# Stick-breaking attention heads: queries on the partitions in place of keys, sums by scans in place of triangle products

## The chip, the cores and the metric

The kernel runs on one core of a Trainium2 chip. TensorE (PE) multiplies matrices and transposes, VectorE (DVE), ScalarE (ACT) and GpSimd (POOL) do the elementwise work, SyncE (SP) issues transfers. The metric is the device time of one execution in microseconds (us), lower is better; a program's time is the median of its runs.

## The reference, cut to what matters

The network has two blocks, each with attention, a gate or recurrence, and a mixture of experts. The change touches one part of the second block: stick-breaking attention of 8 heads with 64 dimensions, on 512 rows behind 16 meta rows.

```python
SB_HEAD_DIM = 64; SB_HEADS = 8; BLOCK = 128; N_META = 16; LEAD_PAD = BLOCK - N_META
def stick_breaking_attention(q, k, v):          # L = 640: 112 pad, 16 meta, 512 rows
    for blk in range(L // BLOCK):
        z = jnp.einsum('bhtd,bhsd->bhts', q[:, :, t0:t1], k[:, :, :t1]) * SB_HEAD_DIM ** -0.5
        valid = (s_pos < t_pos) & (s_pos >= LEAD_PAD)
        log_beta = jax.nn.log_sigmoid(z)
        log_keep = jnp.where(valid, jax.nn.log_sigmoid(-z), 0.0)
        log_tail = lax.cumsum(log_keep, axis=3, reverse=True) - log_keep
        w = jnp.where(valid, jnp.exp(log_beta + log_tail), 0.0)
        outs.append(jnp.einsum('bhts,bhsd->bhtd', w, v[:, :, :t1]))
```

Written with s(z) = log(1 + exp(z)) = max(z, 0) + log(1 + exp(-|z|)), the weight of a key is exp(z minus the sum of s over this key and all later valid keys). Beside it in the same stage stands HGRN2, a gated recurrence of 4 heads with 128 dimensions, which both kernels compute alike: per head 7 levels of scaled products (28 steps in all).

## The kernel before, in words

The 512 rows lie in 4 tiles of 128. The heads stage is a loop over turns and four places in a turn, written out on every engine alike; the order on an engine is that of its code, and engines meet at semaphores. Turn i begins the stick-breaking head i, and in turns 1 to 7 each place holds one of the 28 recurrence steps, step 4(i-1) + place. A step costs PE one product of four 128-column pieces (L2012), POOL two differences (L2982, L2984), ACT one Exp (L2294), DVE two products (L2745, L2750) and a masked read (L2768). Some steps have more: four transposes and a second product (L1887, L2005) at level 0, ACT's chunk exponentials `head_exps` (L2298 to L2305) and a state product (L2019) at level 2, the head's output (L1992, L1994; copied by ACT, L2309) at level 1 of the next head.

A stick-breaking head passes through the loop with the keys on the partitions:

- place 0 of turn h, PE: `scores`, five products of 512, 512, 384, 256 and 128 columns (L1961), 64 deep. DVE scales and masks them into a row buffer of 1792 columns (L2721, L2723, L2725).
- ACT: Abs, Exp (place 0; L2273, L2275) and Ln (place 1; L2280), each over 1792 columns. DVE adds max(z, 0) (L2738, place 2). POOL adds to each key block the blocks behind it (L2967, four instructions).
- turn h + 1, places 1 and 3, PE: `sums_behind`, nine products with triangles of ones (L1969, L1972), 3072 columns in all, so that each key has the sum over itself and all later keys. DVE subtracts them (L2734).
- turn h + 2, ACT: the Exp of the weights at place 0 (L2284). PE: `stick_out` at place 2, 14 products of 64 columns (L1982), copied by ACT (L2288).

Behind the turns the normed outputs of all heads are transposed (`mixed_turned`, L1887, in the order `TURN_ORDER`) and split by ACT and DVE into a high and a low part, and the out product reads them (L1727). The experts of block 2 come after that. Their weights are moved by transfers that SP issues into ring buffers; three of the ring buffers serve the heads stage, and SP waits for its last reads there.

## Time and profile before

| what | value |
|---|---|
| three runs | 1741.6, 1744.52, 1746.47 us; median 1744.52 us |
| profiled execution, its span | 1751.0 us, 1749.3 us |
| busy share of the span: PE, DVE, ACT, POOL | 91%, 47%, 19%, 14% |
| heads stage: first scores to out product | 1026.81 to 1192.58 us |
| turns 2 to 7 | 1060.64 to 1175.28 us, 19.1 us a turn |
| last turns and the end of the stage | 1175.28 to 1192.58 us |

The shares are means over stages that differ: after the stage the experts move 430 GB/s to the end, inside it hardly any. Turn i is counted from the start of its scores on PE. A timeline row gives the start, the time from the first start to the last end of a run of like instructions, the engine, line and operation, the shapes, and in square brackets the idle time before it with what ended it. An f32 product is two instructions in such a row (x28 for 14 products); neighbouring rows overlap by some 0.1 us since PE works ahead, so that costs are taken from start to start.

### The profile page before, as it was taken

The numbers are of one execution on the slowest core, as the hardware profiler recorded it, in microseconds if no ns is written. First come the engines' busy times: TensorE is split into PE (matmuls) and PEld (weight loads), VectorE is DVE, ScalarE is ACT, GpSimd is POOL, SyncE is SP. The second block draws the span as 40 slices with busy tenths as digits, with TensorE's granted clock in tenths as the row PEclk, the third lists the DMA queues.
The fourth block names the chain that finished last, engine by engine and source line by source line (L and its number), as shares of the span: only waits on it lengthen the run. The fifth ranks groups of instructions, "written<-read, shape, count | busy, mean of one in ns | idle before, by whom it ended". The sixth has DMA issues, their size and how long they took to land.

```text
span 1749.3 us, 18915 instructions
## 1 busy us (share of the span) xinstructions
PE 1599.1 (91%) x7674; PEld 1027.3 (59%) x7674; DVE 820.0 (47%) x1360; ACT 335.7 (19%) x574; POOL 240.2 (14%) x298
## 2 busy tenths in 40 slices
PE   7999999999999697788699979999699998999996
PEld 5688888877888332333488866778543333333332
DVE  6898645537374410111742358985533322323232
ACT  3422000027101110111311154541200000101011
POOL 1100003300000311100300024781120000000000
PEclk9999999999999899999799988999799999999998
DMA  5122222220237899999322200015899999999993
GB/s 202 49 96 97 74 97 94 97 81 16 101 140 287 331 380 425 428 427 395 156 96 86 90 19 1 1 49 222 312 341 430 430 429 427 430 430 429 430 430 164
DMA packets 52927, 403.26 MB, mean 231 GB/s; under 512 B 13648, under 2 KB 15056, under 8 KB 23776
## 3 DMA queue, kind: packets, MB, share of 16 engines
q1 hardware_dynamic: 45408, 389.34, 55.3%
q0 software_dynamic: 7424, 12.61, 2.1%
q8 instruction: 65, 1.06, 0.2%
q14 instruction: 30, 0.25, 0.0%
HBM read 397.69 MB, written 16.81 MB: 237 GB/s over the span
## 4 chain that ended last, share of the span: by engine, by line
PE 71%; DMA 16%; DVE 6%; issue 3%; ACT 3%; POOL 2%; SPq 0%; POOLq 0%; DVEq 0%; ACTq 0%
PE bank L1727 37%; PE bank L738 14%; DMA arena<-in_expert_in 6%; PE bank L753 6%; PE bank L717 2%; DMA ring<-in_expert_up 2%; DMA arena<-in_expert_up 2%; DMA arena<-in_expert_gate 2%; DMA ring<-in_expert_gate 2%; DMA arena<-in_expert_out 2%; PE bank L916 1%; PE bank L1719 1%; PE bank L718 1%; PE bank L1838 1%; PE bank L1854 1%
## 5 line engine op out<-in xcount | busy, mean ns | idle before, releaser
L738 PE MATMUL bank<-arena 128*64 128x512 f32 x960 | 276.0, 621 | 26.4 <-DMA arena<-in_expert_in 10.7
L738 PE MATMUL bank<-ring,arena 128*64 128x512 f32 x576 | 183.6, 621 | 9.0 <-DMA ring<-in_expert_in 4.7
L738 PEld LDWEIGHTS bank<-arena 128*64 128x64 f32 x960 | 84.1, 142 | 179.2 <-issue 176.7
L1122 DVE TENSOR_TENSOR resid<-resid,bank 128x512 f32<-128x512 f32 x120 | 80.7, 685 | 202.1 <-PE bank L718 202.1
L2411 DVE CAST ring_high<-ring 128x2048 fp32r<-128x2048 f32 x51 | 62.7, 1229 | 236.9 <-DMA ring<-in_stream_a 145.7
L2412 DVE TENSOR_TENSOR ring_low<-ring,ring_high 128x2048 fp32r<-128x2048 f32 x60 | 138.7, 2312 | 6.3 <-ACT ring_high L2083 4.3
L753 PE MATMUL bank<-arena 128*64 128x512 f32 x448 | 114.4, 595 | 13.8 <-DVE arena L1147 6.5
L1727 PE MATMUL bank<-ring_low,xn_high 128*128 128x512 f32 x288 | 113.0, 392 | 0.3 <-DVE ring_low L2412 0.3
L1727 PE MATMUL bank<-ring_high,xn_high 128*128 128x512 f32 x288 | 112.2, 390 | 0.0
L1727 PE MATMUL bank<-ring_high,xn_low 128*128 128x512 f32 x288 | 112.1, 389 | 0.0
L738 PEld LDWEIGHTS bank<-ring,arena 128*64 128x64 f32 x576 | 55.6, 142 | 66.7 <-issue 66.7
L1143 DVE TENSOR_TENSOR arena<-misc,bank 128x256 f32<-128x256 f32 (+1 forms) x32 | 17.6, 551 | 158.8 <-ACT misc L1028 135.6
L1229 POOL DMA_INDIRECT arena<-xn_rows,token_table x32 | 32.6, 1019 | 416.7 <-PE bank L916 379.6
L753 PE MATMUL bank<-ring,arena 128*64 128x512 f32 x288 | 78.6, 596 | 7.1 <-issue 3.7
L753 PEld LDWEIGHTS bank<-arena 128*64 128x64 f32 x448 | 39.4, 137 | 75.5 <-issue 73.1
L1727 PE MATMUL bank<-xn_low,ring_high 128*128 128x512 f32 x192 | 75.0, 391 | 2.4 <-DVE misc L2547 2.4
L1727 PE MATMUL bank<-xn_high,ring_high 128*128 128x512 f32 x192 | 74.8, 389 | 0.0
L1727 PE MATMUL bank<-xn_high,ring_low 128*128 128x512 f32 x192 | 74.7, 389 | 0.0
L1028 ACT ACTIVATE misc<-bank 128x256 f32<-128x256 f32 (+1 forms) x32 | 15.7, 490 | 294.5 <-PE bank L738 294.5
L1261 POOL TENSOR_SCALAR rstd<-ssq 128x1 f32<-128x1 f32 x25 | 11.0, 442 | 422.0 <-ACT arena L1351 258.9
L1114 DVE SCALAR_TENSOR_TENSOR y_low<-bank,gate_slot,y_high 128x512 fp32r<-128x512 f32 x32 | 24.0, 751 | 91.9 <-ACT y_high L1042 91.9
L717 PEld LDWEIGHTS bank<-y_high,spread 128*128 128x128 f32 x128 | 24.0, 187 | 71.9 <-issue 69.2
(393 smaller groups left out, 3052.9 us busy)
## 6 DMA issues: line engine op xcount, KB each, us to landing
ring<-in_stream_a SPq DMA_DIRECT2D x42, 1024.0 KB, 5.0
arena<-in_expert_gate SPq DMA_DIRECT2D x20, 2048.0 KB, 23.0
arena<-in_expert_in SPq DMA_DIRECT2D x18, 2048.0 KB, 33.8
arena<-in_expert_up SPq DMA_DIRECT2D x18, 2048.0 KB, 24.3
arena<-in_expert_down SPq DMA_DIRECT2D x18, 2048.0 KB, 24.5
ring<-in_expert_up SPq DMA_DIRECT2D x12, 2048.0 KB, 25.1
ring<-in_expert_down SPq DMA_DIRECT2D x12, 2048.0 KB, 24.7
ring<-in_expert_gate SPq DMA_DIRECT2D x12, 2048.0 KB, 24.2
```

Of the source, the lines that this page charges most:

```text
L717: nc.tensor.matmul(bank[bank_at][:, :], w, half_of(y_high[:, p % 2, :], half), start=first, stop=False)
L718: ins = nc.tensor.matmul(bank[bank_at][:, :], w, half_of(y_low[p % 2], half), start=False, stop=last)
L738: last = nc.tensor.matmul(h[side * SLOTS:(side + 1) * SLOTS, :], tokens[:, k, side * SLOTS:(side + 1) * SLOTS], w[:, k * 512:(k + 1) * 512 ...
L753: last = nc.tensor.matmul(bank[6 + n][side * SLOTS:(side + 1) * SLOTS, :], hidden[:, f, side * SLOTS:(side + 1) * SLOTS], w[:, f * D + n * ...
L916: last = nc.tensor.transpose(bank[k // 4][:, k % 4 * P:(k % 4 + 1) * P], m.xg[:, p % XG, k * P:(k + 1) * P], c("ident"))
L1114: V.scalar_tensor_tensor(half_of(y_low[p % 2], half), bank[6 + half][:, :], gate_slot[:, p:p + 1], half_of(y_high[:, p % 2, :], half).bitc ...
L1122: nc.vector.tensor_tensor(place, place, bank[bank_at][:, :], ALU.add).then_inc(m.moe_added, 1)
L1143: V.tensor_tensor(m.act[:, 0:m.width], m.sg[:, 0:m.width], up_of(m), ALU.mult).then_inc(m.act_ready, 1)
L1229: G.indirect_dma_start(m.xg[:, p % XG, :], None, m.xn_rows[:, :], bass.IndirectOffsetOnAxis(ap=m.token_table[:, p:p + 1], axis=0), bounds_ ...
L1727: ins = nc.tensor.matmul(b, left(k)[l_], right(k)[r_], start=(first and k == 0 and i == 0), stop=(last and k == KC // 2 - 1 and i == 2))
L2411: then(V.tensor_copy(hi, ring_raw[n % RING]))
L2412: V.tensor_tensor(lo, ring_raw[n % RING], hi.bitcast(F32), ALU.subtract).then_inc(weights_split, 1)
```

## The change

Queries come to stand on the partitions and keys along the rows. The score buffer has 1344 columns: four diagonal blocks of 128, then for each query tile the 16 meta keys and all earlier blocks (16, 144, 272, 400 columns). Only 16 of the 128 columns of the padded first key block are kept. The sum over later keys becomes eight reversed scans on DVE, of which the last four start from the diagonal block's result. POOL subtracts the sums from the scores in one instruction. PE transposes the exponents, ten blocks of 128 by 128 and four of 16 rows, into four PSUM units, ACT takes the Exp from there into `w_turned`, and `stick_out` reads it. The triangle products, DVE's subtraction and POOL's block sums go. A head runs through two turns in place of three, and there are 9 turns in place of 10. ACT copies two of the three score units and takes Relu in an instruction of its own. The four weight exponentials stand at place 2 behind the next head's Ln, `stick_out` at place 3 ahead of that place's step. The transposes of the normed heads 0, 1 and 2 move ahead, so that 7 and 3 are left for the end. Of the removed code the diff names the functions, whose bodies stand above.

```diff
-    put("strict", np.where(row < col, 0.0, NEG))
+    put("strict", np.where(col < row, 0.0, NEG))
...
+REST_W = [META + t * P for t in range(NT)]
+REST_AT = [SEQ + sum(REST_W[:t]) for t in range(NT)]
+STICK = SEQ + sum(REST_W)
+SCORE_UNITS = ((), (0, 1, 2), (3,))
+TURNED = 10 * P + SEQ
+TURNED_UNITS = (((0, 0), (0, 1), (0, 2), (0, 3)), ((1, 1), (1, 2), (1, 3), (3, 3)), ((2, 2), (2, 3)))
+TURNED_AT = {at: SEQ * n + P * j for n, unit in enumerate(TURNED_UNITS) for j, at in enumerate(unit)}
+META_AT = 10 * P
...
-TURNS = SBH + 2
+TURNS = SBH + 1
...
-TURN_ORDER = (4, 5, 6, 7, 0, 1, 2, 3)
+TURN_ORDER = (4, 5, 0, 1, 2, 6, 7, 3)
...
+                if n == first + 2 * len(STREAM2) - 2:
+                    sp.wait_ge(psum_filled2, U2.filled(("SO", SBH - 1)))
...
             def scores(h):
                 half = slice(SBD * (h % 2), SBD * (h % 2) + SBD)
...
-            def sums_behind(g, blocks):
...
+                def product(out, t, keys_):
+                    return nc.tensor.matmul(out, sbq[half, h // 2, t * P:(t + 1) * P], keys_, start=True, stop=True)
+                b = begin2(("Z", h, 0))
+                for t in range(NT):
+                    last_ = product(b[:, t * P:(t + 1) * P], t, sbk[half, h // 2, (t + 1) * P:(t + 2) * P])
+                end2(last_)
+                for j in (1, 2):
+                    b = begin2(("Z", h, j))
+                    for t in SCORE_UNITS[j]:
+                        a = REST_AT[t] - REST_AT[SCORE_UNITS[j][0]]
+                        last_ = product(b[:, a:a + REST_W[t]], t, sbk[half, h // 2, PAD:PAD + REST_W[t]])
                     end2(last_)
+            def exponents_turned(g):
+                pe.wait_ge(exponents_ready, g + 1)
+                e = zw[g % 2]
+                for j, unit in enumerate(TURNED_UNITS):
+                    b = begin2(("WT", g, j))
+                    for n, (s, t) in enumerate(unit):
+                        a = t * P if s == t else REST_AT[t] + META + s * P
+                        last_ = nc.tensor.transpose(b[:, n * P:(n + 1) * P], e[:, a:a + P], c("ident"))
+                    end2(last_)
+                b = begin2(("WT", g, 3))
+                for t in range(NT):
+                    last_ = nc.tensor.transpose(b[0:META, t * P:(t + 1) * P], e[:, REST_AT[t]:REST_AT[t] + META], c("ident"))
+                end2(last_)
             def stick_out(g):
...
+                wait_read2(pe, ("WT", g, 3))
                 b = begin2(("SO", g))
                 for t in range(NT):
...
+                    out_ = b[:, t * SBD:(t + 1) * SBD]
+                    for s in range(t + 1):
+                        a = TURNED_AT[s, t]
+                        nc.tensor.matmul(out_, w_turned[:, a:a + P], sbv[:, s + 1, g * SBD:(g + 1) * SBD],
+                                         start=(s == 0), stop=False)
+                    last_ = nc.tensor.matmul(out_, w_turned[0:META, META_AT + t * P:META_AT + (t + 1) * P],
+                                             sbv[0:META, 0, g * SBD:(g + 1) * SBD], start=False, stop=True)
...
-                    if sums_blocks(i, place):
-                        sums_behind(i - 1, sums_blocks(i, place))
-                    if place == 2 and i >= 2:
-                        stick_out(i - 2)
+                    if place == 3 and i >= 1:
+                        stick_out(i - 1)
                     if step_after(i, place) is not None:
                         step(step_after(i, place))
+                    if place == 1 and i >= 1:
+                        exponents_turned(i - 1)
...
+            def stick_scores(h):
+                if h >= 2:
+                    act.wait_ge(psum_filled2, U2.filled(("WT", h - 2, 3)))
+                for j in (1, 2):
+                    b, ts = unit2(("Z", h, j)), SCORE_UNITS[j]
+                    a, end = REST_AT[ts[0]], REST_AT[ts[-1]] + REST_W[ts[-1]]
+                    read2(A.activation(zw[h % 2][:, a:end], b[:, 0:end - a], ACT.Copy, scale=SBD ** -0.5))
             def stick_exp(h):
                 v = sps[h % 2]
...
+                wait_read2(act, ("Z", h, 0))
+                wait_read2(act, ("Z", h, 2))
+                A.activation(v, zw[h % 2], ACT.Abs).then_inc(act_step, 1)
                 act.wait_ge(act_step, 2 * h + 1)
                 A.activation(v, v, ACT.Exp, scale=-1.0).then_inc(act_step, 1)
             def stick_log(h):
                 v = sps[h % 2]
+                if h >= 1:
+                    act.wait_ge(sums_ready, h)
+                A.activation(above_zero, zw[h % 2], ACT.Relu).then_inc(log_ready, 1)
...
             def stick_weights(g):
...
+                for j, unit in enumerate(TURNED_UNITS):
+                    b, w = unit2(("WT", g, j)), P * len(unit)
+                    read2(A.activation(w_turned[:, SEQ * j:SEQ * j + w], b[:, 0:w], ACT.Exp))
+                b = unit2(("WT", g, 3))
+                read2(A.activation(w_turned[0:META, META_AT:META_AT + SEQ], b[0:META, :], ACT.Exp))
...
-                    if place == 0 and 2 <= i < SBH + 1:
-                        stick_weights(i - 2)
                     if place == 0 and i < SBH:
+                        stick_scores(i)
...
+                    if place == 2 and i >= 1:
+                        stick_weights(i - 1)
...
-            def stick_subtract(g, blocks):
...
-            def stick_logits(h):
...
+                if h >= 2:
+                    dve.wait_ge(psum_filled2, U2.filled(("WT", h - 2, 3)))
+                b = unit2(("Z", h, 0))
+                read2(V.scalar_tensor_tensor(zw[h % 2][:, 0:SEQ].rearrange("p (t s) -> p t s", s=P),
+                                             b[:, :].rearrange("p (t s) -> p t s", s=P), SBD ** -0.5,
+                                             c("strict")[:, None, :].broadcast_to([P, NT, P]), ALU.mult, ALU.add))
+            def sums_from_last(v, a, w, initial):
+                part = v[:, a:a + w][:, ::-1]
+                return V.tensor_tensor_scan(part, part, above_zero[:, a:a + w][:, ::-1], initial, ALU.add, ALU.add)
+            def stick_sums(h):
+                v = sps[h % 2]
+                dve.wait_ge(log_ready, 2 * h + 2)
+                for t in range(NT):
+                    ins = sums_from_last(v, t * P, P, 0.0)
+                then(ins)
+                for t in range(NT):
+                    ins = sums_from_last(v, REST_AT[t], REST_W[t], v[:, t * P:t * P + 1])
+                ins.then_inc(sums_ready, 1)
...
+                    if place == 2 and i < SBH:
+                        stick_sums(i)
...
-            def sums_of_blocks(g):
...
+            def exponents(g):
+                pool.wait_ge(sums_ready, g + 1)
+                G.tensor_tensor(zw[g % 2], zw[g % 2], sps[g % 2], ALU.subtract).then_inc(exponents_ready, 1)
...
+                    if place == 3 and i < SBH:
+                        exponents(i)
```

In turn 7, PE's rows of before, from the scores to the step of place 2 (L1961 scores, L2012 steps, L1969 and L1972 triangle products, L1982 `stick_out`):

```order
L1961 MATMUL bank<-arena 128x512 x2
L1961 MATMUL bank<-arena 128x384
L1961 MATMUL bank<-arena 128x256
L1961 MATMUL bank<-arena 128x128
L2012 MATMUL bank<-resid 128x128 x4
L1969 MATMUL bank<-ring,cst 128x512
L1972 MATMUL bank<-ring,cst 128x512
L1969 MATMUL bank<-ring,cst 128x512
L1972 MATMUL bank<-ring,cst 128x384
L2012 MATMUL bank<-resid 128x128 x4
L1982 MATMUL bank<-arena 128x64 x14
L2012 MATMUL bank<-resid 128x128 x4
```

And PE's rows of the changed kernel for the whole of turn 7 (L1963 scores, L2029 steps, L1983 and L1987 transposes of the exponents, L1997 and L1999 `stick_out`):

```order
L1963 MATMUL bank<-arena 128x128 x4
L1963 MATMUL bank<-arena 128x16
L1963 MATMUL bank<-arena 128x144
L1963 MATMUL bank<-arena 128x272
L1963 MATMUL bank<-arena 128x400
L2029 MATMUL bank<-resid 128x128 x8
L1983 MATMUL bank<-cst,arena 128x128 x10
L1987 MATMUL bank<-cst,arena 16x128 x4
L2029 MATMUL bank<-resid 128x128 x4
...
L1997 MATMUL bank<-arena,ring 128x64 x4
L1999 MATMUL bank<-arena,ring 128x64
L2029 MATMUL bank<-resid,arena 128x128 x4
```

The triangle products are gone, 14 transposes stand behind the step of place 1, and `stick_out`, which now belongs to the head one turn back, stands between the steps of places 2 and 3.

On ACT, turn 7 of before (L2284 weights of head 5, L2273 Abs, L2275 Exp and L2280 Ln of head 7, L2288 the copy of `stick_out`, L2294 the steps):

```order
L2284 ACTIVATE arena<-arena 128x1792
L2273 ACTIVATE misc<-arena 128x1792
L2275 ACTIVATE misc<-misc 128x1792
L2294 ACTIVATE resid<-resid 128x512
L2280 ACTIVATE misc<-misc 128x1792
L2294 ACTIVATE resid<-resid 128x256
L2288 COPY arena<-bank 128x4x64
```

And turn 7 of the changed kernel (L2294 score copies, L2300 Abs, L2302 Exp, L2308 Relu, L2310 Ln of head 7, L2315 and L2317 weights of head 6, L2321 the copy of `stick_out`, L2327 the steps):

```order
L2294 ACTIVATE arena<-bank 128x432
L2294 ACTIVATE arena<-bank 128x400
L2300 ACTIVATE misc<-arena 128x1344
L2302 ACTIVATE misc<-misc 128x1344
L2327 ACTIVATE resid<-resid 128x512
L2308 ACTIVATE arena<-arena 128x1344
L2310 ACTIVATE misc<-misc 128x1344
L2327 ACTIVATE resid<-resid 128x256
L2315 ACTIVATE ring<-bank 128x512 x2
L2315 ACTIVATE ring<-bank 128x256
L2317 ACTIVATE ring<-bank 16x512
L2321 COPY arena<-bank 128x4x64
```

The weights, which stood ahead of the next head's chain, stand behind all of it: behind copies, Abs, Exp, Relu and Ln of the turn.

## Rows read from the trace of the kernel before

**Rows 1.** Windows: us; PE, PEld, DVE, ACT, POOL busy; PE clock; DMA share; GB/s

```profile
1060.64:1175.28 114.64, 110.43 (x637) 85.69 (x637) 102.48 (x198) 59.88 (x71) 78.81 (x98) 0.96 0.01 2
1175.28:1192.58 17.30, 16.56 (x118) 14.05 (x118) 10.72 (x20) 8.36 (x12) 12.12 (x18) 1.00 0.62 240
```

**Rows 2.** Timeline of PE: starts of turn 2, of turn 8 and of the out product

```profile
1060.64 3.31 PE L1961 MATMUL bank<-arena 64*128 64x512 f32 x10
1175.28 0.63 PE L1887 MATMUL bank<-cst,arena 128*128 128x128 f32 x4 [0.25 <-DVE arena L2734]
1192.58 0.50 PE L1727 MATMUL bank<-ring_low,state_high 128*128 128x512 f32 x1 [0.52 <-DVE state_low L2810]
```

**Rows 3.** Timeline of PE, from turn 5 and turn 6

```profile
1128.18 1.02 PE L1969 MATMUL bank<-ring,cst 128*128 128x512 f32 x2
...
1131.40 1.05 PE L2012 MATMUL bank<-resid 128*128 128x128 f32 x8
1132.30 3.24 PE L1982 MATMUL bank<-arena 128*128 128x64 f32 x28
1135.37 1.13 PE L2012 MATMUL bank<-resid 128*128 128x128 f32 x8
...
1147.30 0.60 PE L1887 MATMUL bank<-cst,ring 128*128 128x128 f32 x4
1147.73 1.06 PE L2005 MATMUL bank<-arena 128*128 128x128 f32 x8
```

**Rows 4.** Timeline of ACT, turn 6

```profile
1146.97 1.68 ACT L2273 ACTIVATE ring<-arena 128x1792 f32<-128x1792 f32 x1
1148.68 1.70 ACT L2275 ACTIVATE ring<-ring 128x1792 f32<-128x1792 f32 x1
1150.29 0.61 ACT L2294 ACTIVATE resid<-resid 128x512 f32<-128x512 f32 x1
1150.81 1.68 ACT L2280 ACTIVATE ring<-ring 128x1792 f32<-128x1792 f32 x1
1152.39 0.56 ACT L2316 COPY ring<-bank 128x512 f32<-128x512 f32 x1
1152.86 0.63 ACT L2294 ACTIVATE resid<-resid 128x512 f32<-128x512 f32 x1
```

**Rows 5.** Timeline of PE: two waits, the second in the heads stage

```profile
790.61 8.78 PE L738 MATMUL bank<-arena 128*64 128x512 f32 x32 [4.18 <-DMA arena<-in_expert_in]
...
1079.91 1.13 PE L2012 MATMUL bank<-resid 128*128 128x128 f32 x8 [2.04 <-DVE resid L2768]
```

**Rows 6.** Windows behind these waits

```profile
790.61:799.39 8.78, 8.78 (x33) 3.21 (x34) 0.00 (x0) 0.00 (x0) 0.00 (x0) 0.81 1.01 426
1081.00:1091.00 10.00, 10.00 (x28) 6.90 (x28) 8.02 (x19) 5.45 (x4) 3.73 (x6) 0.50 0.00 1
1091.50:1095.00 3.50, 3.50 (x14) 1.93 (x13) 1.00 (x2) 2.90 (x5) 0.00 (x0) 1.00 0.00 0
```

**Rows 7.** Timeline of PE around a shorter wait, first block's experts

```profile
707.25 5.33 PE L738 MATMUL bank<-arena 128*64 128x512 f32 x23 [1.75 <-DMA arena<-in_expert_in]
```

**Rows 8.** Window behind it

```profile
707.00:711.00 4.00, 3.75 (x18) 1.61 (x20) 0.00 (x0) 0.00 (x0) 1.01 (x1) 1.00 1.08 454
```

**Rows 9.** Timeline of DVE

```profile
1045.87 3.63 DVE L2702 TENSOR_TENSOR_SCAN arena<-cst,arena 128x128 f32<-128x128 f32 x5
...
1056.12 2.02 DVE L2738 SCALAR_TENSOR_TENSOR misc<-arena,misc 128x1792 f32<-128x1792 f32 x1
...
1090.12 1.69 DVE L2702 TENSOR_TENSOR_SCAN arena<-cst,arena 128x128 f32<-128x128 f32 x5
```

**Rows 10.** Timeline of POOL

```profile
1056.21 2.41 POOL L2984 TENSOR_TENSOR resid<-arena 128x256 f32<-128x256 f32 x1
...
1097.66 0.61 POOL L2984 TENSOR_TENSOR resid<-arena 128x256 f32<-128x256 f32 x1
```

More of the change, by code:

```diff
@@ L233, in first_block_units @@
     return u
-FIRST_T = [max(s, 1) - 1 for s in range(NT2)]
-STICK_W = [SEQ - P * f for f in FIRST_T]
-STICK_AT = [sum(STICK_W[:s]) for s in range(NT2)]
-STICK = sum(STICK_W)
+REST_W = [META + t * P for t in range(NT)]
[6 more added lines that the diff above has]
+META_AT = 10 * P
 STICK_BANKS, STATE_BANKS = (0, 1, 2, 3, 4), (5, 6, 7)
@@ L246 @@
 STEPS = HGH * LEVELS
-TURNS = SBH + 2
+TURNS = SBH + 1
 PRODUCTS_AFTER = (6, 13, 17)
 assert STEPS == PLACES * (SBH - 1)
-def sums_blocks(i, place):
-    if not 1 <= i < SBH + 1:
-        return ()
-    return {1: range(NT2), 3: ()}.get(place, ()) if i == SBH else {1: (0, 1), 3: (2, 3, 4)}.get(place, ())
 def step_after(i, place):
@@ L280, in norm_orders @@
                     sums.append(("state", h - 1))
-            if place == 3 and 2 <= i < SBH + 1:
+            if place == 0 and i >= 2:
                 squares.append(("stick", i - 2))
@@ L284, in norm_orders @@
                 sums.append(("state", HGH - 1))
-            if place == 1 and 3 <= i < SBH + 2:
-                sums.append(("stick", i - 3))
+            if place == 1 and i >= 2:
+                sums.append(("stick", i - 2))
     return squares, sums
@@ L303, in normed_order @@
                 rows.append(("state", n // LEVELS - 1))
-            if place == 2 and i >= 3:
-                rows.append(("stick", i - 3))
+            if place == 2 and i >= 2:
+                rows.append(("stick", i - 2))
     return rows
@@ L354, in second_block_units @@
             if place == 0 and i < SBH:
-                for s in range(NT2):
-                    u.add(("Z", i, s), "dve", STICK_BANKS)
-            for s in sums_blocks(i, place):
-                u.add(("R", i - 1, s), "dve", STICK_BANKS)
-            if place == 2 and i >= 2:
-                u.add(("SO", i - 2), "act", STICK_BANKS)
-            if (i, place) == (SBH, 2):
-                u.add(("mT", 6), "dve", LATE_BANKS)
+                for j in range(3):
+                    u.add(("Z", i, j), "act" if j else "dve", STICK_BANKS)
+            if place == 3 and i >= 1:
+                u.add(("SO", i - 1), "act", STICK_BANKS)
             n = step_after(i, place)
@@ L365, in second_block_units @@
                 step(n)
+            if place == 1 and i >= 1:
+                for j in range(4):
+                    u.add(("WT", i - 1, j), "act", STICK_BANKS)
             if (i, place) == (SBH, 0):
@@ L369, in second_block_units @@
                 u.add(("HO", HGH - 1), "act_state", STATE_BANKS)
-    for k in TURN_ORDER[3:]:
+                for k in (0, 1):
+                    u.add(("mT", k), "dve", LATE_BANKS)
+            if (i, place) == (SBH, 2):
+                for k in (2, 6):
+                    u.add(("mT", k), "dve", LATE_BANKS)
+    for k in (7, 3):
         u.add(("mT", k), "dve", LATE_BANKS)
@@ L1542, in build @@
                         part("state_low", arena_place, base2 + 5120 + HALF_TILE, [KC // 2, SEQ])))
-        zw = [at(arena, i * STICK, [STICK]) for i in range(3)]
+        zw = [at(arena, i * STICK, [STICK]) for i in (2, 3)]
+        above_zero = at(arena, STICK, [STICK])
+        w_turned = at(ring[1], 0, [TURNED])
         sps = [at(ring[0], 0, [STICK]), at(misc, 1024, [STICK])]
@@ L1729, in half_product, with tile_product @@
                 return ins
-            def tile_product(n, pieces, left, right, begin, end, ready=None, behind=None):
+            def tile_product(n, pieces, left, right, begin, end, ready=None, behind=None, rows=lambda i: P):
                 units = [key for key, _, _ in pieces]
@@ L1745, in tile_product @@
                         ends = part == 1 and key not in units[i + 1:]
-                        ins = half_product(banks[key][:, lo:hi], lambda k: left(w, part, i, k),
+                        ins = half_product(banks[key][0:rows(i), lo:hi], lambda k: left(w, part, i, k),
                                            lambda k: right(w, part, i, k), starts, ends)
@@ L2344, in _ @@
                         head_copy(HGH - 1)
-                    if (i, place) == (SBH, 1):
-                        stick_weights(SBH - 1)
-                    if place == 2 and i >= 2:
-                        stick_copy(i - 2)
+                        mixed_high(0)
+                        mixed_high(1)
+                    if place == 2 and i >= 1:
+                        stick_weights(i - 1)
                     if (i, place) == (SBH, 2):
+                        mixed_high(2)
                         mixed_high(6)
+                    if place == 3 and i >= 1:
+                        stick_copy(i - 1)
                     if n is not None:
                         state_copies(n)
-            for k in TURN_ORDER[3:]:
-                mixed_high(k)
+            mixed_high(7)
+            mixed_high(3)
             m = moes[1]
```

113 lines of the change are left out of this document (29 added, 84 removed).

## The prediction

> **What bounds the kernel now.** I read the windows first. Turns 2 to 7 take 114.64 us, PE is busy for 110.43 of them, DVE for 102.48, POOL for 78.81 and ACT for 59.88 [rows 1]. So PE sets the pace of this stage, DVE is close behind, and ACT has half of its time free. The end, from the first transpose of turn 8 to the out product, takes 17.30 us, PE again busy for nearly all of it [rows 1, 2]. The timeline of PE says what a turn is made of, in starts to starts [rows 3]: the first four triangle products, 1920 columns, take 1131.40 - 1128.18 = 3.22 us, so all 3072 columns of a head 5.15; a step's product 0.90; `stick_out` 3.07; four transposes 0.43, or 0.11 each. The five score products take 3.2 [rows 2]. Per turn that is 3.2 + 4 x 0.90 + 5.15 + 3.07 = 15.0. The recurrence's extras (transposes, second, state and output products) come in these six turns to 12.1 us at the same prices and don't change. The rest of the 114.64 is PE's few waits and a stretch of about 10 us at half clock in turn 3 [rows 6].
>
> What the stage gains or loses I carry to the end of the program one to one. Moved data rises only in the last window, to a DMA share of 0.62 [rows 1], when the ring buffers of the heads come free; so the experts' transfers start when this stage lets them, and SP's new wait for the last `stick_out` stands ahead of a single further load, while the first half of the out product still has its weights to work on. I cost it at nothing; without that cover it is the length of a wait of one or two us.
>
> **The change part by part.** *PE.* Scores go from 1792 to 1344 columns: 3.2 becomes 2.4. The triangle products go: -5.15. Fourteen transposes at 0.11 come: +1.6 (the trace has none of 16 rows, so 1.1, if those cost nothing, to 1.6). `stick_out` keeps its 14 products: 3.07. The sum is 2.4 + 3.6 + 1.6 + 3.07 = 10.7 a turn, 64.2 in six, with the extras 76.3. By PE alone turns 2 to 7 would lose over 35 us. That is not what I expect, since PE now waits for ACT in each turn.
>
> *ACT.* An Abs over 1792 takes 1.71 to the next start where the next needs its result, Ln 1.58 where it doesn't, and an instruction over 512 columns 0.52, from PSUM 0.47 [rows 4]. By size 1344 columns cost 1.28 and 1.19. I lay out a turn from the start of its scores: the second score unit can be read at 1.95 (944 of 1344 columns of the 2.4, and a handover that I estimate at 0.3) and the third at 2.75; the two copies, near the 0.47 for 512 columns, end at 3.15, Abs at 4.4, Exp at 5.7, a step's Exp at 6.2, Relu at 7.45, Ln at 8.7, a step's Exp at 9.2. Only then come the four weight exponentials, 1.75 and a handover: 11.1. They need only the transposes, which PE has done at 2.4 + 1.8 + 1.6 = 5.8 or a little later with extras; they stand behind the whole chain of the next head. PE is through with the step of place 2 at 6.7 and stands before `stick_out` until 11.1: a new wait of 3 to 5 us in each turn (less where extras fill it). Queued behind it on PE are `stick_out` (to 14.2), the step of place 3 (15.1) and the next turn's scores, for which ACT waits in turn: the loop closes at 15.2 us. It is ACT's chain and not PE's work that bounds. Extras on that loop are `head_exps` in turns 3 and 5 and copies in 3 and 6 (2.3 + 1.8 + 0.5 on ACT) and PE's extras at place 3 of turns 2, 4 and 6 (1.35 + 1.8 + 0.9), so turns 2 to 7 take 6 x 15.2 + 8.65 = 99.9: **-14.7**.
>
> *DVE and POOL.* A scan of 128 columns costs 1.69 / 5 = 0.34 undisturbed [rows 9], so 1344 columns 3.5; gone is, among others, the addition over 1792 (2.02). Scans run from 8.8 to 12.3, and the products of the step of place 3 are ready before `stick_out` ends at 14.2: hidden by 1 to 2 us. POOL's one subtraction costs at most 0.61 x 1344 / 256 = 3.2 [rows 10] and ends by 15.5, and its transposes come at 19.4: hidden by 3.9. Relu waits for the scans of the head before, which ended in the turn before; it costs nothing.
>
> *Start.* Up to turn 2, PE loses a head's triangle products and two heads' score columns and gains transposes and a `stick_out`: -5.15 - 1.6 + 1.6 + 3.07 = -2.1; the new wait eats some. I take **-1.6**; bounds are -4.2 (the same work at half clock) and +3.5 (a whole wait on top).
>
> *End.* Two transposes of normed heads 0.9, the last recurrence head 1.8, two more 0.9, the exponents' 1.6: 5.2. The weights and handovers bring it to 7.4, `stick_out` to 10.5, and transposing and splitting the state head 7 to 12.4, against 17.3: **-4.9**, from -6.3 (no handovers) to -2.3 (as many again).
>
> At an unchanged clock that is -1.6 - 14.7 - 4.9 = **-21.2**.
>
> *The clock.* The new waits have a price of their own. In the heads stage PE once waits 2.04 us, and behind it the clock is 0.50 for 10 us with PE busy throughout, then 1.00 again [rows 5, 6]: of those 10 us a half is lost, 5.1 with the edges. In the experts of block 1 a wait of 4.18 is followed by 8.78 us at 0.81 of the clock: (1 - 0.81) x 8.78 = 1.7 lost. A wait of 1.75 left it at 1.00 [rows 7, 8]. The waits here would be 3 to 5 us, six times. I price a fall between these rows, 1.7 and 5.1, at 3.4: **+20.4** (10 to 31). Net: -21.2 + 20.4 = -0.8, from -11 to +9.4.
>
> **How that stands to the runs.** The profiled execution took 1751.0, its span 1749.3; the median of the runs is 1744.52. I take the difference from the median: 1743.7, say 1743.
>
> **The rivals.**
>
> *The clock holds, or falls once or twice.* For it: the window of turns 2 to 7 has a mean clock of 0.96 despite short waits [rows 1], and extras fill a part of the new ones. Against it: one wait of 2.04 was enough [rows 5, 6]. Then -21.2 to -13: 1723 to 1732.
>
> *Slower: the half clock outlasts the turns.* If PE, after a fall, doesn't come back before the next wait, it works at half clock all the time and its own work, 76.3, takes 152.6: longer than 114.64. The waits then vanish, since PE is late for everything, and the clock might be expected to rise; but the stretch of 10 us at 0.50 had no wait in it either [rows 6]. Place: turns 2 to 7. It decides from the point at which the half clock takes more than about seven tenths of the turns' time. Price: +38 - 1.6 - 4.9 = +31.5 and some 6 more where the end too is at half, so 38 at the most; from +10, where each fall costs the 5.1 of the dearer row: 1755 to 1782, middle 1768.
>
> *DVE becomes the bound through POOL.* Five scans took 3.63 where POOL worked beside them and 1.69 elsewhere, 2.15 times as long; POOL's difference took 2.41 where it began 0.09 behind DVE's addition of 2.02, and 0.61 elsewhere [rows 9, 10]. With that factor the new scans take 7.5 and end at 16.3; the products of the step of place 3 follow, PE's step comes at 17.3 and the turn ends at 18.2, 3.0 later: 6 x 3.0 = +18, so -21.2 + 18 = -3.2 with the clock held, which is no sure thing as PE then waits twice: 1741 to 1751. Against it: POOL has only the steps' differences to do at that place, and it waits for the scans with the long subtraction itself.
> The Trainium skill (SBUF — State Buffer, "Who interferes with whom") has such a rule: a VectorE instruction with two inputs in SBUF and a GpSimd instruction that reads SBUF hold the shared port to the exclusion of the other for their whole length. By that rule a scan delays POOL and POOL a scan by the length of what runs, and the trace agrees: 2.41 is near 2.02 + 0.61 - 0.09 = 2.54 [rows 9, 10].
>
> **How the numbers follow.** The forecast, a fall in each turn that about eats the gain, 0.45 (own range 1733 to 1754); the clock holds 0.25; slower 0.20; scans stretched 0.10. The predicted time is the forecast's, 1743. A difference of 0.3%, 5.2 us, is about what a measurement of this kernel can tell from none: faster is below 1739.3, slower above 1749.7. The forecast's case splits 0.15 faster, 0.19 the same, 0.11 slower; the second is all faster, the third all slower, the fourth 0.02, 0.07 and 0.01. Sums: faster 0.42, same 0.26, slower 0.32. The range from 1723, where the second case ends, to 1765, in the lower half of the third, leaves out less than two in ten.
>
> **What would show it.** Right: PE idle for 3 to 5 us ahead of the first product of `stick_out` in turns 2 to 7, ended by ACT's exponentials on 16 rows; on ACT no gap between Ln of a head and the weights of the head before; a granted clock that falls after these waits, and a mean for turns 2 to 7 well below 0.96. Scans of a head at about 3.5 us. Out product 12 to 13 us behind the start of turn 8 if the clock is full. Wrong: a clock at 1.00 through the turns, then the second rival holds and turns 2 to 7 take about 100; PE without waits, then PE's sum bounds, by 76 us at full and up to 152 at half clock; a wait of the step of place 3 for DVE's products, then it is the scans. What would make the whole wrong is a loop that closes elsewhere than through the weights, for one if the second score unit is read later than I take it.

## The result: slower, and the profile after

The changed kernel takes 1774.51 us in the median against 1743.33 before: ratio 1.0164, interval [1.0138, 1.0191], 31 us slower. The forecast was 1743, and its range ended at 1765.

Windows of the profiled execution after: turns 2 to 7, then the end of the stage from the first transpose of turn 8 to the out product (columns as in [rows 1]).

```profile
1062.78:1198.63 135.85, 121.12 (x649) 107.14 (x649) 89.68 (x162) 66.51 (x106) 74.32 (x86) 0.71 0.02 9
1198.63:1214.39 15.76, 13.27 (x87) 11.27 (x86) 9.55 (x15) 7.10 (x13) 5.48 (x8) 0.82 0.09 25
```

Turns 2 to 7 take 135.85 us where [rows 1] had 114.64, at a granted clock of 0.71 where it was 0.96. (Of TensorE's two clock levels 1.00 is the upper and 0.50 the lower; a value between them is the mean of a stretch that had both.) The whole stage, from the first scores (1027.43) to the out product, takes 187.0 us against 165.8: +21.2. Most of the other 10 us lie in the execution that was profiled before: it took 1751.0, 7.7 above the median. Profiled once more (below), the stage took 159.7.

The timeline of PE after, end of turn 3 and start of turn 4 (L2029 step, L1997 and L1999 `stick_out`, L1963 scores), with a window behind it:

```profile
1094.81 1.06 PE L2029 MATMUL bank<-resid 128*128 128x128 f32 x8
1099.57 0.69 PE L1997 MATMUL bank<-arena,ring 128*128 128x64 f32 x2 [3.70 <-ACT ring L2317]
...
1107.07 2.08 PE L2029 MATMUL bank<-resid 128*128 128x128 f32 x8
1109.07 5.22 PE L1963 MATMUL bank<-arena 64*128 64x128 f32 x16
```

```profile
1099.60:1119.60 20.00, 20.00 (x77) 17.47 (x78) 11.16 (x17) 6.83 (x10) 10.22 (x12) 0.50 0.00 0
```

The wait for the weights is there, 3.70 us, and behind it the clock stays at 0.50 for 20 us in which PE is never idle. `stick_out` takes 7.5 us, the scores 5.15. But the clock also falls where there was no wait. Turn 6 of the same execution:

```profile
1170.26 0.39 PE L2011 MATMUL bank<-ring 128*128 128x128 f32 x2
1170.48 0.33 PE L1997 MATMUL bank<-arena,ring 128*128 128x64 f32 x2
...
1174.26 0.68 PE L1999 MATMUL bank<-arena,ring 16*128 16x64 f32 x2
1174.87 2.08 PE L2029 MATMUL bank<-resid 128*128 128x128 f32 x8
```

```profile
1172.00:1174.00 2.00, 2.00 (x17) 1.82 (x16) 1.54 (x3) 0.00 (x0) 2.00 (x3) 1.00 0.03 8
1174.50:1177.50 3.00, 3.00 (x14) 2.88 (x15) 0.52 (x1) 0.90 (x2) 3.00 (x3) 0.50 0.00 0
```

PE is busy through all of `stick_out`, and the clock falls to half at its end. The last `stick_out`, all of it at full clock, shows a second thing:

```profile
1207.52 0.43 PE L1997 MATMUL bank<-arena,ring 128*128 128x64 f32 x2
1207.88 0.43 PE L1999 MATMUL bank<-arena,ring 16*128 16x64 f32 x2
1208.24 0.66 PE L1997 MATMUL bank<-arena,ring 128*128 128x64 f32 x4
...
1211.40 0.43 PE L1999 MATMUL bank<-arena,ring 16*128 16x64 f32 x2
1211.76 1.07 PE L1889 MATMUL bank<-cst,arena 128*128 128x128 f32 x4
```

It takes 1211.76 - 1207.52 = 4.24 us for the same number of products that took 3.07 in [rows 3]. A product of 16 rows goes from start to start in 0.36 us where one of 128 rows takes 0.22, and the first product of 128 rows behind it takes 0.36 as well: 0.14 for each change of the row count, about eight changes per head.

### The profile page after: what moved, and what is told of

Same layout as the page of the kernel before. It is cut to its first block, busy times and chain, and to the rows that moved or that the text cites. A ratio compares the mean times of both kernels' runs of the same rounds, so it can differ in the third digit from the quotient of the medians.

```text
span 1771.8 us, 18931 instructions
## 1 busy us (share of the span) xinstructions
PE 1606.0 (91%) x7690; PEld 1048.3 (59%) x7690; DVE 804.8 (45%) x1320; ACT 344.8 (19%) x622; POOL 225.1 (13%) x274
## 4 chain that ended last, share of the span: by engine, by line
PE 76%; DMA 13%; ACT 5%; DVE 3%; issue 2%; POOL 1%; SPq 0%; POOLq 0%; ACTq 0%; DVEq 0%
PE bank L1729 38%; PE bank L736 15%; PE bank L751 7%; DMA ring<-in_expert_in 3%; DMA arena<-in_expert_in 2%; PE bank L715 2%; PE bank L1997 2%; DMA ring<-in_expert_up 2%; DMA arena<-in_expert_up 2%; DMA arena<-in_expert_gate 2%; DMA arena<-in_expert_out 2%; PE bank L1963 1%; PE bank L914 1%; PE bank L716 1%; PE bank L1721 1%
```

## The experiments

Clock and us are those of turns 2 to 7 (from the scores of turn 2 to the first transpose of turn 8) in each run's profile. The paragraphs below name the run that they tell of, and "ratio" is to the kernel before on the same chip.

| run | median us | ratio, interval | turns 2-7 us | clock |
|---|---|---|---|---|
| changed kernel | 1774.5 | 1.0164 [1.0138, 1.0191] | 135.9 | 0.71 |
| e1_weights_first | 1756.6 | 1.0074 [1.0049, 1.0099] | 122.1 | 0.79 |
| e2_out_next_turn | 1755.7 | 1.0065 [1.0046, 1.0085] | 127.0 | 0.73 |
| e3_meta128 | 1753.1 | 1.0054 [1.0032, 1.0077] | 124.7 | 0.79 |
| e4_fill | 1771.3 | 1.0161 [1.0133, 1.0190] | 132.1 | 0.85 |
| e5_out_next_meta128 | 1746.7 | 1.0019 [1.0005, 1.0034] | 120.6 | 0.81 |
| e6_first_meta128 | 1752.4 | 1.0041 [1.0025, 1.0057] | 118.3 | 0.81 |
| e7_before_short | 1758.8 | 1.0088 [1.0063, 1.0114] | 116.4 | 0.97 |
| e8_fill_meta128 | 1752.8 | 1.0049 [1.0032, 1.0067] | 117.2 | 0.93 |
| e9_split_pool | 1742.4 | 0.9984 [0.9965, 1.0003] | 114.2 | 0.82 |
| e10_no_waits | 1738.0 | 0.9964 [0.9947, 0.9981] | 108.2 | 0.91 |
| e11_sixteen_rows | 1747.6 | 1.0020 [1.0002, 1.0038] | 116.9 | 0.78 |
| before_again | 1741.6 | 0.9991 [0.9968, 1.0013] | 109.8 | 1.00 |

**Order alone (e1, then e2).** In e1 the weights stand ahead of the next head's Relu and Ln, and the scans behind the step of place 3:

```diff
+                    if place == 1 and 1 <= i < SBH:
+                        stick_weights(i - 1)
                     if place == 1 and i < SBH:
                         stick_log(i)
...
-                    if place == 2 and i >= 1:
+                    if (i, place) == (SBH, 2):
                         stick_weights(i - 1)
...
-                    if place == 2 and i < SBH:
+                    if place == 3 and i < SBH:
                         stick_sums(i)
```

> ScalarE's weight exponentials stand ahead of the next head's Relu and Ln, and VectorE's scans behind the step of place 3; nothing else differs from the changed kernel (1774.5 us, turns 2 to 7 135.9 us at a clock of 0.71). Theory A, the wait ahead of stick_out is what drops the clock: that wait shrinks from 2 to 4 us to about 1.4, the clock holds near 1, a turn takes 14 to 15 us, turns 2 to 7 about 88, the program about 1727. Theory B, stick_out with its four products of 16 rows and the 64-deep scores behind it drop the clock by themselves, waits or not: the clock falls in every turn in or behind stick_out, a turn takes 18 to 20 us, the program 1750 to 1765.

The wait for the weights goes, 18 us come back, the clock rises little (0.71 to 0.79): the time is theory B's. Its fall in every turn is not: in turns 2, 4 and 6 the clock is 1.00 through all of `stick_out` (4 us of PE busy behind 1074.2, 1111.8 and 1159.7), though four of its products have 16 rows. Other waits, up to 3.8 us, for VectorE's products and a copy of ScalarE, took the place of the old one. More telling is the other order, e2, of which PE's part is shown (the copy, the norm and VectorE's scans move with it):

```diff
-                    if place == 3 and i >= 1:
-                        stick_out(i - 1)
+                    if place == 0 and i >= 2:
+                        stick_out(i - 2)
```

> stick_out of a head is moved to place 0 of the next turn, behind the scores (the last head's stays), its copy and its norm behind it, and VectorE's scans behind the step of place 3. TensorE then waits for ScalarE's weights nowhere in turns 2 to 7. Theory A (waits drop the clock): clock near 1, turns bound by TensorE's work of some 14 us, turns 2 to 7 about 84 to 90 us, the program 1724 to 1730. Theory B (stick_out and the scores drop it): the clock falls in each turn with no wait ahead of it, turns 2 to 7 105 to 120 us, the program 1745 to 1760.

No wait for the weights in turns 2 to 7, and the clock is 0.73. Turn 3 of this run, PE's windows:

```profile
1073.94:1078.00 4.06, 4.06 (x26) 3.20 (x25) 4.02 (x9) 1.15 (x3) 2.38 (x3) 1.00 0.00 0
1078.50:1088.50 10.00, 10.00 (x44) 9.53 (x45) 7.71 (x12) 2.99 (x4) 5.21 (x6) 0.50 0.00 0
```

Scores and the first half of `stick_out` run at full clock without a gap, then the clock falls inside `stick_out` and is at half for 10 us. The last waits ahead of it were 0.39 and 0.45 us, over 5 us earlier. From 1138.25 on PE waits for nothing for over 25 us, and the clock falls inside `stick_out` of turn 6 at 1143 and, after 10 us at 1.00 again, inside that of turn 7 at 1163.7. Theory A is refuted as the only cause: waits aren't needed for a fall. The program came to 1755.7, within what B gave, turns 2 to 7 above it.

**The rows of the meta products (e3).** Beside the edit shown, two instructions of ScalarE fill the added rows with zeros, once, ahead of the stage:

```diff
-                    last_ = nc.tensor.matmul(out_, w_turned[0:META, META_AT + t * P:META_AT + (t + 1) * P],
-                                             sbv[0:META, 0, g * SBD:(g + 1) * SBD], start=False, stop=True)
+                    last_ = nc.tensor.matmul(out_, w_turned[:, META_AT + t * P:META_AT + (t + 1) * P],
+                                             sbv[:, 0, g * SBD:(g + 1) * SBD], start=False, stop=True)
```

> The four products of stick_out for the meta keys read all 128 partitions (112 of them zeros) in place of 16. stick_out takes 4.2 us at full clock in the changed kernel, where 14 products took 3.07 before. If the 16-row products are what lengthens it, it goes back to 3.1. Theory A (waits drop the clock): turns 2, 3, 5 and 7 keep their falls; gain 7 to 9 us from stick_out alone, 1765 to 1768. Theory B with the 16-row products as the cause: the falls without a wait (turns 4 and 6 and turn 1) vanish and the mean clock of turns 2 to 7 rises from 0.71 to 0.8 or more, 1745 to 1760.

About 20 us come back from rows that hold only zeros (21 between the medians, 19 by the ratios). `stick_out` is at 3.07 again where the clock is full:

```profile
1160.86 0.33 PE L1997 MATMUL bank<-arena,ring 128*128 128x64 f32 x2
1161.03 0.39 PE L1999 MATMUL bank<-arena,ring 128*128 128x64 f32 x2
...
1163.93 1.11 PE L2029 MATMUL bank<-resid 128*128 128x128 f32 x8
```

That is 1.1 us in each of 8 heads, 9 us. Between the two profiles the stage is 14.7 us shorter (187.0 to 172.2), so that some 6 of it go with the clock, 0.79 for 0.71; the other difference lies outside the stage and isn't explained. The time is in theory B's range, the clock just under its 0.8. In this run's turn 6 nothing waits ahead of `stick_out` and the clock holds; behind its waits of 1.5 to 3.7 us (turns 2, 3, 4, 5, 7) it falls as before.

**The wait filled (e4, then e8).**

```diff
-                wait_read2(pe, ("WT", g, 3))
                 b = begin2(("SO", g))
+                for _ in range(4):
+                    nc.tensor.matmul(b[:, :], c("ident"), cst[:, 0:SEQ], start=True, stop=True)
+                wait_read2(pe, ("WT", g, 3))
```

> Ahead of the wait for the weights TensorE does four idle products of 128x512 (0.86 us each at full clock) into the bank that stick_out then overwrites, so that the wait is filled and nothing else moves. Theory A (waits drop the clock): the clock stays near 1, the turn is set by ScalarE's chain at 17 to 18.5 us, turns 2 to 7 104 to 112 us, the program 1743 to 1752. Theory B (stick_out itself): the clock falls in stick_out all the same, and the fill costs its time on top in the turns where TensorE is late: 135 us or more, the program 1772 to 1790.

The wait of turn 3 shrinks to 0.27 us, and the clock still falls in that `stick_out`, at 1103.1:

```profile
1100.20 0.43 PE L1999 MATMUL bank<-arena,ring 128*128 128x64 f32 x2 [0.27 <-ACT ring L2319]
```

The time is near theory B's, 132.1 us and 1771.3; the mean clock rises to 0.85, and the fill costs what that gives. With 128 rows as well, e8:

> The changed kernel with the meta products on 128 partitions, and the four idle products of 128x512 ahead of the wait for the weights. Theory C: with the few rows gone the filled wait no longer drops the clock (the run with the fill alone still had falls, and so had the run with 128 partitions alone): mean clock of turns 2 to 7 over 0.92, ScalarE's chain sets the turn at 17 to 18 us, turns 2 to 7 103 to 110 us, the program 1728 to 1740. Theory D: falls go on, 1753 to 1770, the fill on top of the 1753 of the run with 128 partitions alone.

The clock is 0.93, as theory C said, the time 1752.8, as it did not: I had counted the fill, some 3.4 us a turn, as hidden in the wait. PE also waits elsewhere for VectorE, up to 2.35 us, and there the fill hides nothing; that this is what the time went to is read from the waits and not tested.

**Few rows in the kernel before (e7).** There PE waits little and the scores are wide:

```diff
+                        lo = 96 if s == 0 else 0
-                        last_ = nc.tensor.matmul(b[:, t * SBD:(t + 1) * SBD], zw[g % 3][:, a:a + P],
-                                                 sbv[:, s, g * SBD:(g + 1) * SBD], start=(s == 0), stop=(s == t + 1))
+                        last_ = nc.tensor.matmul(b[:, t * SBD:(t + 1) * SBD], zw[g % 3][lo:P, a:a + P],
+                                                 sbv[lo:P, s, g * SBD:(g + 1) * SBD], start=(s == 0), stop=(s == t + 1))
```

> The kernel before, with one edit: the four products of stick_out for the first key block read partitions 96 to 127 alone (the others hold pad keys of weight 0). TensorE does the same number of products in the same order and gains no wait. Theory C (products of few rows lengthen stick_out and drop the clock without a wait): stick_out goes from 3.07 to about 4.2 us, 1.1 x 8 = 9 us, and the clock falls behind it in some turns, 3 to 6 us each: 1755 to 1785. Rival (the clock of the changed kernel falls for its waits and its narrow scores, the few rows only cost time): 9 us at most and a clock of turns 2 to 7 that stays at 0.95: 1745 to 1754.

1758.8: some 15 us from this edit alone. Its `stick_out` of turn 3, and windows around it:

```profile
1088.53 4.31 PE L1983 MATMUL bank<-arena 32*128 32x64 f32 x28
1092.68 1.68 PE L2013 MATMUL bank<-resid 128*128 128x128 f32 x8
```

```profile
1089.00:1093.00 4.00, 4.00 (x29) 3.60 (x30) 3.70 (x7) 2.41 (x8) 3.92 (x4) 1.00 0.00 0
1093.50:1096.00 2.50, 2.50 (x9) 1.80 (x8) 0.92 (x2) 0.28 (x1) 2.34 (x4) 0.50 0.02 7
```

`stick_out` goes from 3.07 to 4.15, about 9 us in all heads, and the clock falls at its end with PE busy on both sides, in turns 3 and 4 for some 3.5 us each and once behind turn 7 for 13. PE's last wait ahead of the fall at 1093.0 was 1.41 us and ended at 1076.38. So few rows do both, and the changed kernel's other parts aren't needed for it, but they don't drop the clock each time: in the clock of turns 2 to 7 (0.97) the rival was nearer, four of the six turns had no fall. The execution profiled was the shortest of four, 1753.0, some 6 us under the median, so that these rows show about 10 of the 15 us.

**Both causes gone (e5 and e6, then e9, e10 and e11).**

> Both edits together: stick_out in the next turn behind the scores (no wait for the weights) and its four meta products on 128 partitions. Theory C, the clock falls from two causes, waits of TensorE and the products of 16 rows, and each alone is enough: with both gone it stays near 1, turns 2 to 7 take TensorE's work, about 84 to 92 us, the program 1705 to 1720, well under the kernel before. Theory D, products of at most 128 columns with 64-deep scores are too light for the full clock whatever their rows: the clock still falls in most turns, turns 2 to 7 110 us or more, the program 1735 to 1755.

> The weights ahead of Relu and Ln, VectorE's scans behind the step of place 3, and the meta products on 128 partitions. Waits of 0.3 to 2 us for VectorE's products stay (they stood in the run with the weights first alone). Theory C: few falls are left, mean clock of turns 2 to 7 over 0.9, these turns 92 to 105 us, the program 1715 to 1735. Theory D: clock below 0.85, 1740 to 1755.

Theory C's clock and times were missed by both: 1746.7 and 1752.4, clock 0.81. The times are those of theory D. Its reason, that this work is too light whatever waits, isn't borne out by e5: there no fall is left without a wait. But four came behind waits for VectorE's products, one of them here in turn 3, and half clock lasted as long as with 16 rows: 20 us in e5 (1127.5 to 1147.8) and 17 in e6 (1131.0 to 1148.0, PE busy for all of it, behind a wait of 2.32). So few rows can start a fall, but they aren't needed to keep the clock low. DVE and POOL of e5 show where the lateness of turn 3 begins:

```profile
1086.78 1.16 PE L2031 MATMUL bank<-resid 128*128 128x128 f32 x8 [0.54 <-DVE resid L2792]
1091.51 2.08 PE L2031 MATMUL bank<-resid 128*128 128x128 f32 x8 [3.56 <-DVE resid L2792]
```

```profile
1076.60 3.24 DVE L2792 TENSOR_TENSOR resid<-resid,arena 128x256 f32<-128x256 f32 x1
...
1082.19 0.42 DVE L2792 TENSOR_TENSOR resid<-resid,arena 128x256 f32<-128x256 f32 x1
```

```profile
1081.98 1.32 ACT L2307 ACTIVATE misc<-arena 128x1344 f32<-128x1344 f32 x1 [5.62 <-DVE arena L2763]
```

```profile
1076.44 3.12 POOL L3004 TENSOR_TENSOR arena<-arena,ring 128x1344 f32<-128x1344 f32 x1 [1.60 <-DVE ring L2770]
```

A product of 0.42 us takes 3.24 when it starts just behind POOL's subtraction of 3.12. DVE comes to the score unit late by it, ACT waits 5.62 us for that, its Exp for a later step is late in turn, then DVE's product with it, and PE waits 3.56 us, until 1091.51. The Trainium skill (SBUF — State Buffer, "Who interferes with whom") says that a VectorE instruction with two inputs in SBUF contends with a GpSimd instruction that reads SBUF, and that the shared port is an exclusive lock; the trace agrees, POOL's subtraction ends at 1076.44 + 3.12 = 1079.56, and the product at 1079.84. If so, shorter instructions help, e9:

```diff
-                G.tensor_tensor(zw[g % 2], zw[g % 2], sps[g % 2], ALU.subtract).then_inc(exponents_ready, 1)
+                z, w = zw[g % 2], STICK // 4
+                for a in range(0, STICK, w):
+                    ins = G.tensor_tensor(z[:, a:a + w], z[:, a:a + w], sps[g % 2][:, a:a + w], ALU.subtract)
+                ins.then_inc(exponents_ready, 1)
```

> The run with stick_out in the next turn and 128 partitions (1746.7 us; no fall without a wait, but four falls behind waits for VectorE's products, two of them half clock for 17 and 20 us), with one more edit: GpSimd's subtraction over 1344 columns is cut into four of 336. In that run a product of VectorE that takes 0.42 us took 3.24 beside the subtraction's 3.12. Theory E, VectorE and GpSimd exclude each other for a whole instruction: that product falls to about 1.2, the waits of 2.2, 3.6 and 2.9 shrink by up to 2 us each, one or two falls fewer, 1732 to 1742. Rival: the pieces just follow each other and hold VectorE as long: 1745 to 1749.

1742.4, at the upper edge of theory E: the product at that place takes 1.11, and the wait at the end of turn 3 is 2.52 us in place of 3.56.

```profile
1077.58 1.11 DVE L2792 TENSOR_TENSOR resid<-resid,arena 128x256 f32<-128x256 f32 x1
```

```profile
1090.46 1.16 PE L2031 MATMUL bank<-resid 128*128 128x128 f32 x8 [2.52 <-DVE resid L2792]
```

The clock still falls behind it, and the one or two falls fewer didn't come: there are four again in turns 2 to 7. Then the order, e10:

```diff
+                    if place == 0 and i < SBH:
+                        stick_scores(i)
                     if n is not None:
                         step(n)
...
+                    if (i, place) == (0, PLACES - 1):
+                        dve.wait_ge(keys_ready, 1)
+                        head_products(0)
                     if place == 3 and i < SBH:
                         stick_sums(i)
...
-PRODUCTS_AFTER = (6, 13, 17)
+PRODUCTS_AFTER = (6, 13, 20)
...
+                    if n in (3, 11, 19):
+                        head_exps((3, 11, 19).index(n) + 1)
```

> On top of the split subtraction three edits of order that take away TensorE's waits for VectorE: VectorE reads the first score unit ahead of the step of place 0, ScalarE's chunk exponentials of the recurrence stand at the end of their turn (or of turns 1, 3, 5, behind place 3), and the first head's products stand ahead of the first scans. Theory C (waits and few-row products are the two causes, each fall lasting until the work is dense again): clock of turns 2 to 7 over 0.9, these turns 85 to 100 us, the program 1712 to 1730. Theory D (this work is too light for the full clock anyway): clock under 0.8, 1740 or more.

1738.0, ratio 0.9964 with all of its interval below 1: faster than the kernel before on the same chip by 4 us, though its time is 8 us above theory C's. The clock came out as theory C had it:

```profile
1053.93:1162.14 108.21, 94.45 (x677) 86.18 (x677) 95.79 (x172) 69.85 (x114) 80.63 (x104) 0.91 0.03 11
```

DVE, busy 95.79, now has more to do than PE, 94.45, and waits of 1.9 to 2.7 us for it are left. Three falls are left in turns 2 to 7, each in or behind such a wait and none in `stick_out`; a wait of 2.29 us at 1134.48 left the clock at 1.00. With 16 rows put back into this kernel (the edit of e3 undone), e11:

> The fastest run so far (no waits for the weights, split subtraction, three edits of order, meta products on 128 partitions: 1738.0 us, clock of turns 2 to 7 0.91) with the four meta products of each head back on 16 partitions, and nothing else. Rival (16 rows only cost their time): stick_out 1.1 us longer in 7 turns and at the end, clock still about 0.9, 1744 to 1748. Theory C (16 rows drop the clock without a wait): falls inside stick_out with TensorE busy ahead of them, clock of turns 2 to 7 0.72 to 0.8, 1750 to 1765.

The clock does what theory C said, the time what the rival said. Turns 2 to 7, and turn 3:

```profile
1054.71:1171.57 116.86, 114.59 (x678) 103.28 (x677) 95.48 (x172) 70.18 (x111) 80.51 (x104) 0.78 0.03 10
```

```profile
1076.00:1079.00 3.00, 3.00 (x20) 2.45 (x19) 3.00 (x5) 2.27 (x4) 2.16 (x3) 1.00 0.00 0
1080.00:1086.00 6.00, 6.00 (x27) 5.76 (x28) 4.24 (x9) 0.43 (x2) 4.07 (x6) 0.50 0.00 0
```

The clock falls in each of the six turns, in or just behind `stick_out`, with PE busy ahead of it, mean 0.78. The program is 9.6 us longer, about the 1.1 us of each head. PE is busy for 114.59 of the 116.86 us of turns 2 to 7, where it was 94.45 of 108.21: the half clock filled time in which PE otherwise waited. So what a fall costs depends on what else is late.

**The kernel before, again (before_again).**

> The kernel before once more, with a profile. Its first profiled execution took 1751.0 us, its timed runs 1743 in the median. If falls of the clock come and go between executions, the heads stage (165.8 us then, clock 0.96 in turns 2 to 7 with one stretch of 10 us at 0.50) takes another time now, 160 to 172 us; if not, 165 to 166.

```profile
1077.15 1.13 PE L2012 MATMUL bank<-resid 128*128 128x128 f32 x8 [2.05 <-DVE resid L2768]
```

```profile
1078.21:1088.21 10.00, 10.00 (x51) 6.88 (x51) 9.74 (x23) 6.65 (x7) 3.89 (x6) 1.00 0.00 1
```

The same wait as in [rows 5], 2.05 us, left the clock at 1.00, where [rows 6] has 0.50 for 10 us. Turns 2 to 7 took 109.8 us, the stage 159.7, 6.1 less and just below the range that I gave. The same wait drops the clock in one of the two executions and not in the other.

## Why the prediction was wrong, step by step

- **Products at full clock**: transposes came as priced, 1093.28 to 1094.81 in turn 3 is 1.53 (1.6); scores took 2.69 (1086.03 to 1088.72) against 2.4. The step that failed is "`stick_out` keeps its 14 products: 3.07": it takes 4.24, since four of the 14 have 16 rows. I had priced by count from rows that hold none with few rows, and gave it no bound.
- **ACT's chain** held, the loop did not close through it. In turn 3 I had the weights done at 11.1 + 2.3 = 13.4 us behind the scores; they are, at 1099.5 - 1086.0 = 13.5. But the waits ahead of `stick_out` in turns 2 to 7 were 1.97, 3.70, 0.17, 2.52, none and 2.11 us: 3 to 5 in one turn of six. With PE busy for 121.12 of the 135.85 us its own work at a low clock bounds, and not ACT.
- **The clock** was the larger failure: "+20.4", six falls at 3.4 us, only behind waits. At a mean of 0.71, turns 2 to 7 lose (1 - 0.71) x 135.85 = 39 us of full-speed time, a part of it in waits. Turns 4 and 6 fell with no wait to speak of (0.17 and none); e2, e7 and e11 show the cause, the products of few rows, which drop the clock in some turns and not in each (e1, e7). And a fall lasted up to 20 us with PE busy; the two that I priced between lasted 3 and 10 [rows 6]. The trace before had one of 17 us, from 1036.6 to 1053.6 about its wait of 5.13 us, and I left it out of the price.
- **The sum.** 99.9 forecast; 6 x 1.1 for `stick_out` and 6 x 0.3 for scores make 108.3; the remaining 27.5 to 135.85 are left for the clock, in place of 20.4, and for waits for VectorE's products that I took as hidden (2.23 us in turn 5, 1.54 in turn 7); the two aren't separated. The start was +1.5 and not -1.6: the first recurrence head's products stand behind the first head's scans on DVE, so that PE waits 13.88 us at 1045.53 for them, where it waited 5.13 before (rows below). The end gained 1.5 and not 4.9, at a clock of 0.82.
- **The base.** I subtracted from turns that held a fall of their own, which isn't in every execution (before_again), and then applied the difference to the median of the runs: some 6 us of the 31.
- **The rivals.** Nearest was the slower one, half clock that outlasts the turns, with 1755 to 1782 and a chance of 0.20: turns 3 to 4 show it, 20 us at half with PE busy. Its place was right, its trigger half of the truth. The scans were not stretched to 7.5 us: they took 3.7 to 4.1, and the last head's, with POOL's instructions beside them, 5.4 (1187.24 to 1192.62). POOL's subtraction held up the step's products instead (e5).

The rows behind the second and the fourth point: scores, step, transposes and the last weight exponential of turn 3, then the first product of `stick_out` in turns 2, 4, 5 and 7 (turns 3 and 6 stand above); behind them PE's wait in the start, before and after.

```profile
1086.03 2.76 PE L1963 MATMUL bank<-arena 64*128 64x128 f32 x16
1088.72 1.16 PE L2029 MATMUL bank<-resid 128*128 128x128 f32 x8
...
1093.28 1.25 PE L1983 MATMUL bank<-cst,arena 128*128 128x128 f32 x10
```

```profile
1098.95 0.57 ACT L2317 ACTIVATE ring<-bank 16x512 f32<-16x512 f32 x1
```

```profile
1076.33 0.44 PE L1997 MATMUL bank<-arena,ring 128*128 128x64 f32 x2 [1.97 <-ACT ring L2317]
...
1122.81 0.43 PE L1997 MATMUL bank<-arena,ring 128*128 128x64 f32 x2 [0.17 <-ACT ring L2317]
...
1146.13 0.69 PE L1997 MATMUL bank<-arena,ring 128*128 128x64 f32 x2 [2.52 <-ACT ring L2317]
...
1189.27 0.69 PE L1997 MATMUL bank<-arena,ring 128*128 128x64 f32 x2 [2.11 <-ACT ring L2317]
```

```profile
1037.69 1.11 PE L1887 MATMUL bank<-cst,ring 128*128 128x128 f32 x4 [5.13 <-DVE ring L2789]
```

```profile
1045.53 1.11 PE L1889 MATMUL bank<-cst,ring 128*128 128x128 f32 x4 [13.88 <-DVE ring L2819]
```

Shown: few rows lengthen `stick_out` (e3, e7, e11) and drop the clock without a wait, in some turns (e2, e7) or in all six (e11), though not each time (e1, e7); waits drop it as well, not in every execution (e3, e5, before_again); POOL's long subtraction blocks DVE (e5, e9). Not separated: whether it is the few rows themselves or the gaps of 0.14 us between the products that lower the clock, and what the 64-deep narrow scores add. Open: what keeps the clock at half for up to 20 us with PE busy, since it does so without few rows too (e6).

## What to carry to other kernels

Price a product by its shape, its rows too: a few products of 16 rows between products of 128 cost more than padding them with zeros. Look at the granted clock of each stretch, not only at waits: a fall can come with TensorE busy, and here one lasted up to 20 us. Before a change is measured against one profile, profile the kernel twice.

## What the runs showed of the hardware that was not expected

- Each change between products of 128 and of 16 rows costs 0.14 us (0.36 against 0.22 from start to start); with 32 rows `stick_out` took 4.15. The Trainium skill (TensorEngine Tiling (Array Packing), "Key Properties") says that a change of tiling mode drains the engine; the 0.14 us would fit it if a product of 16 rows is such a mode, and no run here shows a drain.
- The clock fell from 1.00 to 0.50 with PE busy without a gap for 3 to 4 us and more ahead of it (e2, e7, e11), and stayed at 0.50 with PE busy for 20 us with few rows (changed kernel) and for 17 without (e6).
- Padding the meta keys from 16 to 128 rows of zeros made the changed kernel about 20 us faster.
